# Opening of a two-layer Mamba-2 and MLA trunk: input in four column blocks, first projection unit before the narrow dt chunk

## The diff under test

x comes in four transfers of 512 columns with a semaphore each. The `ln_mix` rows have a transfer and a semaphore of their own and are turned first, alone; the other eleven small transfers go from SyncE's queue to GpSimd's, and their transpose runs after the third chunk of the first unit. The SyncE queue loads the first weight chunk at once, the second and third once x block 1 has landed, and the rest once block 3 has; the parameter rows follow behind these. The first unit (pair B) takes chunk pairs as soon as their block of x is split, with the work on the other blocks hung between its chunks. The narrow chunk comes second, and the dt chain behind it is hung one unit later.

```diff
--- before.py
+++ after.py
@@ -211,15 +211,17 @@
 
         cs_t = sq_sb[0:HEADS, :, 0:P]
         cs_dram = nc.dram_tensor("cumulative", (NT, HEADS * P), F32, kind="Internal").ap()
-        dt_t = r_sb[0:HEADS, 0, 0:TOK]
+        dt_t = sq_sb[0:HEADS, 0, 0:TOK]
 
         pairs = lambda v: v[:, :].rearrange("p (a b) -> p a b", a=2)
         first_psum = ((tp[:, 0:2], tp[:, 2:4]), (pairs(mid[0]), pairs(mid[1])),
-                      (pairs(bank[2]), pairs(bank[3])), (pairs(bank[0]), pairs(bank[1])))
+                      (pairs(bank[0]), pairs(bank[1])), (tp[:, 0:2], tp[:, 2:4]))
+        mix_psum, rows_psum, dt_psum = bank[3], mid[0], mid[1][0:HEADS, 0:TOK]
         first_tmp = (tmp[:, :, :], k_t, q_t, tmp[:, :, :])
 
 
         s_raw = [sem(f"loaded{n}") for n in range(RAW)]
+        s_x = [sem(f"x_in{n}") for n in range(NB)]
         S = {n: sem(n) for n in (
 
             "hi",
@@ -242,8 +244,10 @@
 
             "setup",
             "vec",
+            "mix",
+            "warm",
             "loads",
-            "xin", "pin",
+            "pin",
             "Tv", "vt",
             "rope_arg", "rope",
 
@@ -343,29 +347,26 @@
                     for k in range(2):
                         load(v[:, bass.ds(r0 + 2 * k, 2), c512(512 * n)])
 
-            def rows(column, vec):
-
-                sp.dma_start(vrows[column % P:column % P + vec.shape[0], column // P], vec)\
-                    .then_inc(S["vec"], 16)
-
-            def row128(v):
-                return v.rearrange("(a b) -> a b", b=P)
-
-            rows(V_MIX, ln_mix.rearrange("l (a b) -> (l a) b", b=P))
-            rows(V_MLP, ln_mlp.rearrange("l (a b) -> (l a) b", b=P))
-            rows(V_PLE, ple_norm.rearrange("l (a b) -> (l a) b", b=P))
-            rows(V_KVIN, row128(kv_in_norm))
-            rows(V_CKV, row128(ckv_norm))
-            rows(V_CQ, row128(cq_norm[0]))
-            rows(V_KN, row128(k_nope_norm))
-            rows(V_QN, row128(q_nope_norm[0]))
-            taps = ssm_conv_w[0].rearrange("k (a b) -> (k a) b", b=P)
-            rows(V_CONV, taps[0:P])
-            rows(V_CONV + P, taps[P:CONV_W * CONV_TILES])
-            rows(V_CONV + CONV_W * CONV_TILES, row128(ssm_conv_b[0]))
-            rows(V_SSM, row128(ssm_norm[0]))
+            first = row_tiles(in_w)
+
+            def first_chunk(k):
+                load(first[:, 2 * k:2 * k + 2, c512(COL_B)])
+
+            first_chunk(0)
+            sp.dma_start(vrows[0:ln_mix.shape[0] * KT, 0], ln_mix.rearrange("l (a b) -> (l a) b", b=P))\
+                .then_inc(S["mix"], 16)
+            sp.wait_ge(s_x[1], 16)
+            first_chunk(1)
+            first_chunk(2)
+            sp.wait_ge(s_x[NB - 1], 16)
+            for k in range(3, KT // 2):
+                first_chunk(k)
+            for n, v in enumerate((ssm_dt_bias[0], ssm_a_log[0], ssm_d[0], q_rope_norm[0], k_rope_norm)):
+                sp.dma_start(bc[:, n], v.partition_broadcast(P)).then_inc(S["loads"], 16)
+            sp.dma_start(pos_i[:, :], positions[0].rearrange("(t p) -> p t", p=P),
+                         allow_slow_non_contiguous=True).then_inc(S["loads"], 16)
             load(row_tiles(in_w)[:, :, COL_DT:COL_DT + HEADS], narrow)
-            for n in range(4):
+            for n in range(1, 4):
                 unit(in_w, c512(COL_B + 512 * n))
             for g in range(2):
                 unit(in_w, c512(COL_X + GW * g))
@@ -443,7 +444,8 @@
 
             values = (-0.5, EPS, 1.0 / D, 1.0 / LORA, 1.0 / NOPE, 1.0 / ROPE)
             for n, v in enumerate(values):
-                pool.memset(power[:, n], v)
+                last = pool.memset(power[:, n], v)
+            last.then_inc(S["warm"], 1)
             pool.memset(ident[:, :], 0.0)
             pool.memset(upper[:, :], 1.0)
             pool.memset(identb[:, :], 0.0)
@@ -463,6 +465,27 @@
                 last = pool.memset(freq[:, n:n + 1], float(np.float32(THETA) ** np.float32(-n / HALF)))
             last.then_inc(S["setup"], 1)
 
+            def rows(column, vec):
+
+                pool.dma_start(vrows[column % P:column % P + vec.shape[0], column // P], vec)\
+                    .then_inc(S["vec"], 16)
+
+            def row128(v):
+                return v.rearrange("(a b) -> a b", b=P)
+
+            rows(V_MLP, ln_mlp.rearrange("l (a b) -> (l a) b", b=P))
+            rows(V_PLE, ple_norm.rearrange("l (a b) -> (l a) b", b=P))
+            rows(V_KVIN, row128(kv_in_norm))
+            rows(V_CKV, row128(ckv_norm))
+            rows(V_CQ, row128(cq_norm[0]))
+            rows(V_KN, row128(k_nope_norm))
+            rows(V_QN, row128(q_nope_norm[0]))
+            taps = ssm_conv_w[0].rearrange("k (a b) -> (k a) b", b=P)
+            rows(V_CONV, taps[0:P])
+            rows(V_CONV + P, taps[P:CONV_W * CONV_TILES])
+            rows(V_CONV + CONV_W * CONV_TILES, row128(ssm_conv_b[0]))
+            rows(V_SSM, row128(ssm_norm[0]))
+
             def root(src, n, dst):
 
                 m = dst.shape[1]
@@ -480,7 +503,7 @@
 
             stream_root(0)
 
-            pool.wait_ge(S["vt"], 1)
+            pool.wait_ge(S["vt"], 2)
             pool.wait_ge(S["dt_exp"], 1)
             pool.wait_ge(S["si"], 4)
             pool.wait_ge(S["cs_out"], 16 * NT)
@@ -603,25 +626,18 @@
                 return dst[0][:, 4 * blk:4 * blk + 4]
 
 
-            for t in range(NT):
-                act.dma_start(h[:, t], x[0, t * P:(t + 1) * P, :]).then_inc(S["xin"], 16)
-            for n, v in enumerate((ssm_dt_bias[0], ssm_a_log[0], ssm_d[0], q_rope_norm[0], k_rope_norm)):
-                act.dma_start(bc[:, n], v.partition_broadcast(P)).then_inc(S["loads"], 16)
-            act.dma_start(pos_i[:, :], positions[0].rearrange("(t p) -> p t", p=P),
-                          allow_slow_non_contiguous=True).then_inc(S["loads"], 16)
-            act.wait_ge(S["xin"], 16 * NT)
-
+            x_in = x[0].rearrange("(t p) n -> p t n", p=P)
             for blk in range(NB):
-                act_hi(tiles(xa, blk), first_tmp[blk])()
-            split()
-            for blk in range(NB):
-                sums(0, blk, None)()
+                act.dma_start(h[:, :, c512(512 * blk)], x_in[:, :, c512(512 * blk)]).then_inc(s_x[blk], 16)
+            act.wait_ge(S["warm"], 1)
+            act.activation(junk[:, 0, 0:16], power[:, 0], ACT.Copy)
 
             def take_narrow(dst, pair, late=1):
 
                 def job(before):
                     act.wait_ge(S["used"], before + late)
-                    act.activation(dst, acc[pair][0][0:HEADS, 0:TOK], ACT.Copy).then_inc(S["nt"], 1)
+                    src = acc[pair][0][0:HEADS, 0:TOK] if pair else dt_psum
+                    act.activation(dst, src, ACT.Copy).then_inc(S["nt"], 1)
                 return job
 
             def rope_sines(before):
@@ -629,7 +645,6 @@
                 act.wait_ge(S["rope_arg"], 1)
                 act.activation(sin[:, :, :], ang, ACT.Sin)
                 act.activation(cos[:, :, :], turns, ACT.Sin).then_inc(S["rope"], 1)
-                act.wait_ge(S["rs"], 1)
 
             def softplus(before):
                 act.wait_ge(S["dt_x"], 1)
@@ -702,13 +717,28 @@
                 return {3: [rows_out(pair)], 5: [conv_first(taps)], 7: [conv_silu(dst)]}
 
             static = taps_t[:, :, D_INNER // P:]
-            unit({2: [take_narrow(dt_t, "A", 0)], 3: [rope_sines], 5: [softplus]})
+
+            def x_sums(blk):
+                def job(before=None):
+                    act.wait_ge(s_x[blk], 16)
+                    sums(0, blk, None)()
+                return job
+
+            def first_hi(blk):
+                return act_hi(tiles(xa, blk), first_tmp[blk])
+
+            unit({0: [first_hi(0), x_sums(0)], 1: [first_hi(1), x_sums(1), first_hi(2)], 2: [first_hi(3), x_sums(2)],
+                  3: [x_sums(3)], 7: [rope_sines]})
+            split()
+            act.wait_ge(S["rs"], 1)
             for n in range(4):
-                if n == 1:
+                if n == 2:
                     weights(None)
                 jobs = conv_jobs("BA"[n % 2], static[:, :, 4 * n:4 * n + 4],
                                  bct[:, n // 2, 4 * (n % 2):4 * (n % 2) + 4])
-                if n == 1:
+                if n == 0:
+                    jobs = {2: [take_narrow(dt_t, None, 0)], 3: jobs[3], 5: [softplus], 6: jobs[5], 7: jobs[7]}
+                if n == 2:
                     jobs[4] = [cumulative_out]
                 unit(jobs)
             unit(conv_jobs("B", gcv, xs_t))
@@ -973,10 +1003,16 @@
 
 
             on("Tv")
-            for n, cols in enumerate(V_ROWS):
-                last = dve.tensor_copy(vt[:, P * n:P * n + cols], bank[0][:, P * n:P * n + cols])
-            last.then_inc(S["vt"], 1)
+            dve.tensor_copy(vt[:, V_MIX:V_MLP], mix_psum[:, 0:V_MLP - V_MIX]).then_inc(S["vt"], 1)
             dve.wait_ge(S["vt"], 1)
+
+            def other_rows(before):
+                on("Tv")
+                for n, cols in enumerate(V_ROWS):
```

(77 more changed lines are left out.)

## The program it belongs to

```python
def rmsnorm(x, g):
    y = x * lax.rsqrt(jnp.mean(x * x, axis=-1, keepdims=True) + EPS)
    return y * g

def mamba2_mixer(hn, w_in, conv_w, conv_b, dt_bias, a_log, d_skip, norm_g, w_out):
    zxbcdt = hn @ w_in                                   # 2048 -> 10304
    z = zxbcdt[..., :D_INNER]                            # 4096
    xbc = zxbcdt[..., D_INNER:D_INNER + CONV_DIM]        # x 4096, B 1024, C 1024
    dt = zxbcdt[..., D_INNER + CONV_DIM:]                # 64
    xbc = silu(causal_depthwise_conv(xbc, conv_w, conv_b))
    dt = softplus(dt + dt_bias)
    y = ssd_chunked_scan(xs * dt[..., None], dt * -exp(a_log), bm, cm) + d_skip * xs
    y = rmsnorm_by_group(y * silu(z), norm_g)
    return y @ w_out

for i in range(2):
    h = h + (mamba2_mixer, mla_mixer)[i](rmsnorm(h, ln_mix[i]), ...)
    h = h + square(relu(rmsnorm(h, ln_mlp[i]) @ mlp_w1[i])) @ mlp_w2[i]
    h = h + sigmoid(rmsnorm(h, ple_norm[i]) @ ple_gate_w[i]) * (p[i] @ ple_proj_w[i])
```

## The kernel as it stood

| | before |
|---|---|
| time, median of 3 runs | 2691.85 us (2691.37 to 2693.55) |
| span of the profiled execution | 2692.3 us |
| TensorE matmul busy | 2624.0 us (97%) |
| VectorE busy | 1571.0 us (58%) |
| ScalarE busy | 1270.4 us (47%) |
| GpSimd busy | 121.0 us (4%) |
| mean traffic | 178 GB/s |

### Profiler output for the unedited kernel

One profiled execution on the slowest core, in us unless ns is written; L12 is line 12 of the kernel. 1 busy time (PEld: TensorE's weight loads), 2 busy tenths in 40 slices (PEclk: granted clock), 3 DMA queues, 4 the chain that ended last, 5 costly groups with the idle time before them and its releaser, 6 DMA issues.

```text
span 2692.3 us, 33510 instructions
## 1 busy us (share of the span) xinstructions
PE 2624.0 (97%) x12154; PEld 2173.7 (81%) x12154; DVE 1571.0 (58%) x1766; ACT 1270.4 (47%) x1505; POOL 121.0 (4%) x234
## 2 busy tenths in 40 slices
PE   7999999999999999999999998899999999999998
PEld 6888888888788888888888886778888888888887
DVE  5677777776755554555555665556555555555554
ACT  5654455544444443443444555644444434434453
POOL 0000000000000000000000004220000000000000
PEclk9999999999999999999999998999999999999999
DMA  6655565555565666666655543345666666665553
GB/s 209 188 183 176 189 195 187 185 187 165 158 189 190 190 187 189 188 188 195 187 185 186 183 138 95 100 133 182 187 193 189 186 193 187 188 193 185 189 180 125
DMA packets 251163, 479.56 MB, mean 178 GB/s; under 512 B 19882, under 2 KB 22964, under 8 KB 250804
## 3 DMA queue, kind: packets, MB, share of 16 engines
q1 hardware_dynamic: 246196, 464.78, 55.3%
q0 software_dynamic: 2880, 10.49, 1.3%
q10 hardware_dynamic: 1984, 2.85, 0.3%
HBM read 475.90 MB, written 2.16 MB: 178 GB/s over the span
## 4 chain that ended last, share of the span: by engine, by line
PE 88%; issue 6%; POOL 3%; DVE 2%; ACT 1%; DMA 0%; SPq 0%; POOLq 0%; ACTq 0%; DVEq 0%
PE acc L1364 28%; PE acc L1366 28%; PE acc L1365 28%; PE tp L1416 3%; PE mid L1494 1%; POOL small L471 1%; DVE w_lo L934 1%; ACT w_hi L550 0%; DVE xa_lo L951 0%; DVE tmp L960 0%; DMA scratch<-in_ssm_norm 0%; POOL scratch L520 0%; POOL scratch L524 0%; PE tp L1496 0%; POOL scratch L523 0%
## 5 line engine op out<-in xcount | busy, mean ns | idle before, releaser
L934 DVE TENSOR_TENSOR w_lo<-raw,w_hi 128x1024 fp32r<-128x1024 f32 (+1 forms) x890 | 1085.3, 1225 | 1032.7 <-ACT w_hi L550 1032.5
L550 ACT ACTIVATE w_hi<-raw 128x1024 fp32r<-128x1024 f32 (+1 forms) x890 | 933.3, 1054 | 1150.8 <-PE acc L1366 1150.8
L1364 PE MATMUL acc<-w_hi,xa_hi 128*128 128x512 f32 x2016 | 796.9, 395 | 2.8 <-ACT scratch L569 2.0
L1366 PE MATMUL acc<-w_hi,xa_lo 128*128 128x512 f32 x2016 | 787.2, 390 | 0.0
L1365 PE MATMUL acc<-w_lo,xa_hi 128*128 128x512 f32 x2016 | 786.8, 390 | 0.0
L1364 PE MATMUL acc<-w_hi,ya_hi 128*128 128x512 f32 (+1 forms) x1504 | 591.3, 393 | 10.4 <-DVE w_lo L934 7.2
L1366 PE MATMUL acc<-w_hi,ya_lo 128*128 128x512 f32 (+1 forms) x1504 | 584.5, 389 | 0.0
L1365 PE MATMUL acc<-w_lo,ya_hi 128*128 128x512 f32 (+1 forms) x1504 | 584.1, 388 | 0.0
L1364 PEld LDWEIGHTS acc<-w_hi,xa_hi 128*128 128x128 f32 x2016 | 379.4, 188 | 82.0 <-issue 3.9
L1366 PEld LDWEIGHTS acc<-w_hi,xa_lo 128*128 128x128 f32 x2016 | 379.7, 188 | 79.9
L1365 PEld LDWEIGHTS acc<-w_lo,xa_hi 128*128 128x128 f32 x2016 | 379.9, 188 | 78.0 <-issue 1.7
(11 more groups left out here) (215 smaller groups left out, 1186.3 us busy)
## 6 DMA issues: line engine op xcount, KB each, us to landing
raw<-in_mlp_w SPq DMA_DIRECT2D x512, 512.0 KB, 3.7
raw<-in_ssm_in_w SPq DMA_DIRECT2D x161, 512.0 KB, 4.3
raw<-in_ssm_out_w SPq DMA_DIRECT2D x64, 512.0 KB, 4.0
raw<-in_ple_gate_w SPq DMA_DIRECT2D x64, 512.0 KB, 4.7
raw<-in_mla_out_w SPq DMA_DIRECT2D x32, 512.0 KB, 3.7
scratch<-cumulative POOLq DMA_DIRECT2D x16, 512.0 KB, 6.3
raw<-in_ple_proj_w SPq DMA_DIRECT2D x8, 512.0 KB, 4.7
raw<-in_w_dq SPq DMA_DIRECT2D x8, 512.0 KB, 4.3
```

The lines of the kernel that those rows point to most:

```text
L550: act.activation(w_hi[:, g % SPL, :, 0:cols], raw[:, g % RAW, :, 0:cols], ACT.Copy)\
L934: dve.tensor_tensor(w_lo[:, g % SPL, :, 0:cols], raw[:, g % RAW, :, 0:cols], w_hi[:, g % SPL, :, 0:cols].bitcast(F32), ALU.subtract).then_ ...
L1364: pe.matmul(dst, xh, wh, start=first and k == 0, stop=False)
L1366: mm = pe.matmul(dst, xl, wh, start=False, stop=last and k == 1)
```

## A guess before measuring

TensorE, busy for 97% of the span, was taken as the bound. An opening ending 14.7 us earlier, less 2, 1 and 1 to 2 us, left about 10.5 us: 2681.3 us, range 2677.0 to 2686.5.

## Timing with the edit

The edit hardly moved the run time (-0.4%).

The changed kernel takes 2681.62 us (median of 5 runs, 2681.08 to 2684.16), where the kernel before took 2691.85 (5 runs beside it, 2690.74 to 2695.44): the ratio is 0.996, with a 95% interval from 0.9949 to 0.9971. It is faster by about 10.2 us, 0.4%. The profiled execution has a span of 2679.8 us.

A forecast was written before the change was run, and what follows sets the result against it.

The forecast's parts named there:

- The end moves by what TensorE's work starts earlier: Whole kernel: TensorE is busy for 97% of the span, so its earlier start, less new gaps, moves the end.
- Block 0 of x turned by 8 us, then two gains and one remainder, start near 12 us: Opening: after block 0, VectorE's gains at 1.29 us and a remainder at about 1.22 let TensorE start near 12 us.
- From there VectorE sets the pace, and the fourth chunk's `w_lo` is what TensorE waits for last, at about 22 us: First unit: that `w_lo` is VectorE's twelfth step, at about 22 us; afterwards ScalarE and VectorE outrun TensorE.
- First unit and narrow chunk end near 42 us, 14.7 earlier than before: Opening's end: five more chunks 13.6 us, turning rows 0.9, narrow chunk 5.3; near 42 us against 56.7 before.
- 2 us lost to half clock in the gappy start: Opening on TensorE: a deduction of 2 us from the gain, for half clock while its work has gaps.
- 1 us lost to the small transfers on GpSimd's queue: Behind the first unit's third chunk: TensorE waits for the small transfers, a deduction of 1 us.
- 1 to 2 us of one stall behind the next unit, from the later conv: After the next unit: the later conv holds up ScalarE's following split, a deduction of 1 to 2 us.

## Afterwards

### Why the prediction was right, and which of its steps were not

The main cause: TensorE has nearly no slack after the opening (it is busy for 97% of the span, 98% after the change), so the time is set by how early it gets weights to work on, and before, it got none until all four blocks of x were turned, multiplied and split, since VectorE formed the first weight chunk's remainder behind all of them. In the changed kernel TensorE's first matmul on weights ran at 13.67 us, where it had run at 27.50. With the changed kernel made to wait for all of x before its first unit, that matmul ran at 23.01, and the time was 2692.3 us, as before the change (2692.0, median of 27 runs beside it), where the changed kernel took 2681.62. At a fixed point of the work near 150 us the change had won 10.42 us and this wait took 8.77 of them away, about 1.8 of these by the half clock that followed the idle time (estimate from its first three chunks, 9.94 us instead of 8.2).

What was predicted was 2681.3 us, in a range from 2677.0 to 2686.5; 2681.62 was measured. Point by point:

- The end moves by what TensorE's work starts earlier. Right: 10.42 us at the fixed point, 10.2 in the medians. As far as the medians show, nothing later took any of it back.
- Block 0 of x turned by 8 us, then two gains and one remainder, start near 12 us. Too early by 1.7 us. Block 0 itself landed only at about 7.3 us, and the rows of `ln_mix`, which TensorE turns before it, at about 7.5, behind a weight chunk of 512 KB in the same queue. Turning block 0 then took 1.97 us, since TensorE still ran at half speed (block 3, turned at 16.55, took 1.04), and the first gain began at 9.84. So the order of the transfers cost at most 0.5 us of this (7.84 less 7.33); most is the landing of x and the slow turning. In a kernel where the 16 KB of `ln_mix` went first in the queue they were there by 3.83 us, but there x, in two transfers of 1 MB, let TensorE start to turn it only at 9.05.
- From there VectorE sets the pace, and the fourth chunk's `w_lo` is what TensorE waits for last, at about 22 us. VectorE did set the pace, but the chunk was the third: its `w_lo` began at 19.96, behind the gain of block 3, which had waited for TensorE to turn that block (0.55 us), and TensorE took the chunk up at 21.33. By the time of the fourth chunk (24.73) nothing was awaited.
- First unit and narrow chunk end near 42 us, 14.7 earlier than before. They ended at 43.89, where they had ended at 56.71, so 12.8 us earlier: this term was too large by 1.9 us, which is the late start of the points above.
- 2 us lost to half clock in the gappy start. This step failed. Ahead of and between the first chunks TensorE's pauses were 1.64 and 1.01 us, and the granted clock stayed at 1.00 (2.4 GHz). It fell to 0.50 (1.2 GHz) in the longer idle time before the change, between 20.6 and 27.5 us. How near this was is not known: in a kernel that began the narrow chunk block by block a pause of 2.77 us was enough, and cost about 1.3 us (its narrow chunk took 6.79 us, against 5.45 at full clock). What half speed did cost the changed kernel lay earlier, about 0.9 us in the turning of block 0.
- 1 us lost to the small transfers on GpSimd's queue. It did not occur; TensorE turned the rows of these small vectors at 24.15 without waiting.
- 1 to 2 us of one stall behind the next unit, from the later conv. Right, in size and cause: a wait of 1.64 us at 68.87. With the rows turned one chunk earlier and the taps one remainder earlier, the wait was gone, 1.92 us were won at the fixed point, and the kernel took 2679.91 us.

So 12.8 us, less 1.9 for the stall and about 0.5 for work that now lies behind that end (mostly the turning of the narrow chunk's result, 0.35 us), gives the measured 10.4. Forecast were 14.7 less 4 to 5, that is 9.7 to 10.7, of which 10.5 was taken. The total came out within 0.3 us in part by luck, because a start put too early and deductions put too high cancelled.

How the gain divides was not predicted; the runs show it within limits. With the kernel before given `ln_mix` alone in its transfer, 2.95 us were won at the fixed point and 2.0 in the medians (2690.04 us): the small transfers are a minor part. With the narrow chunk in addition begun block by block, still as the first, it was 9.06 us (2683.87 us, 10.55 below the kernel before beside it). The rest at the fixed point, 1.36 us, is the net of the wide unit first, x in column blocks, the table load moved ahead, the clock that stayed up (about 1.3 us) and the new stall of about 1.9 us, which the changed kernel has alone; the runs do not divide it further, and the medians do not show it at all. The wide unit first is thus no condition for the gain, only a refinement. Since openings with the same code differed by 0.2 to 0.7 us between executions, none of these parts is known to better than that.

The clock is no cause of its own: with 55 idle transposes that held it at 1.00 in the kernel before, 0.90 us were won at the fixed point, 0.24 of them ahead of the stretch in question, and the time was 2692.12 us. Without early weights TensorE only ran into the next wait for `w_lo`, 0.49 us long. It matters as a companion: a late start brings it down, and then the first chunks are slow too.

The Trainium skill, "TensorE: Matmul & The Clock Gate", section "What's actually happening", says that the throttled clock is the default and that activity releases it. The trace agrees: before the change TensorE was busy again from 27.50 us, the granted clock was 0.50 from 28 to 30 us and 1.00 from 32 to 34, and it stayed at 1.00 where TensorE was kept busy with transposes.

### What to carry to other kernels

Where one engine is the limit for the whole span, look at what it waits for before its first real work, and move the first weight's preparation ahead of the rest of the input's: the order of the jobs on the helping engines held 6 us here (6.11 at the fixed point), more than any transfer. Before a delay is put down to one input, look when the others landed: here `ln_mix` came last, but x was only 0.2 us ahead of it. Expect back a part of what an early start promises, since work that used to hide in the wait (here 0.65 us of turning) comes onto the path, and a reordered chain makes its own stalls. A fixed point of the work, the same in all traces, resolves parts of 1 to 3 us that the medians of runs that spread over 5 us do not, but not parts under the 0.7 us by which the same opening differed between executions.

### What was unexpected of the hardware

- Transposes of the identity, 55 in 6.17 us, held the granted clock at 1.00 through a stretch where it fell to 0.50 without them.
- A pause of 2.77 us brought the granted clock to 0.50 in one kernel, and pauses of 1.64 us left it at 1.00 in another.
- The granted clock stands at 1.00 in the first stretches of every trace, though 128 by 128 transposes took about 420 ns each there and 273 ns later.
- A transfer of 16 KB issued 0.5 us behind one of 512 KB on the same queue landed by 7.63 us; issued first, by 3.83. Whether the order in the queue alone made this difference is open, since x also came in other transfers beside it; a run with `ln_mix` first in the changed kernel was not made.
